# A latent-attention head loop on Trainium2: query tiles in falling order, fillers spread, mask joined with the maximum

## The edit

Query tiles of a head go in falling order of their keys. The projections and the value matmuls are placed anew, the latter cut into pieces that may lie in different units. The mask is now a wide array `future` (zeros, then the negated diagonal mask) and one operation adds it to the whole score tile and reduces; for that the queries are negated and scaled in advance through `q_norm_g`, so that a minimum takes the place of the maximum and needs no scaling behind it. The first group's transposed probabilities get buffers of their own; one of them takes the room of `gate_row`, whose two rows are therefore loaded after the head loop.

```diff
-ORDER = [4, 5, 6, 7, 0, 1, 2, 3]
+ORDER = [7, 6, 5, 4, 3, 2, 1, 0]
...
 def parts_at(h, n):
 
     parts = []
-    if n == 1 and h % 2 == 0 and h:
-        parts += [("v", h // 2, 0), ("v", h // 2, 2)]
+    if h % 2 == 0 and h:
+        parts += {1: [("v", h // 2, 0)], 4: [("v", h // 2, 2)]}.get(n, [])
     if h + 1 < NH:
-        if n == 3:
-            parts += [("k", h + 1, 1)]
-        if n == 4:
-            parts += [("q", h + 1, 1)]
-        if n == 5 and h % 2:
+        parts += {2: [("q", h + 1, 1)], 3: [("k", h + 1, 1)], 6: [("k", h + 1, 0), ("q", h + 1, 0)]}.get(n, [])
+        if n == 7 and h % 2:
             parts += [("v", (h + 1) // 2, 4), ("v", (h + 1) // 2, 6)]
-        if n == 6:
-            parts += [("k", h + 1, 0), ("q", h + 1, 0)]
     return parts
+
+
+def values_at(h, n):
+
+    pieces = []
+    if h % 2:
+        pieces += {0: [(h - 1, 0, 0, 2)], 1: [(h - 1, 0, 2, 4)], 4: [(h, 1, 0, 4)], 5: [(h, 1, 4, 8)]}.get(n, [])
+    else:
+        if n == 0 and h:
+            pieces += [(h - 1, 0, 0, 4)]
+        pieces += {5: [(h, 1, 0, 4)], 7: [(h, 1, 4, 8)]}.get(n, [])
+    return pieces
...
+def bank_of(part):
+    return 2 + (PART_NO[part] - 1) % 4 if part in FIRST_PARTS else PART_BANK[part[0], part[2]]
+
+
+def last_in_bank(part):
+
+    return max([PART_NO[p] for p in PART_NO if PART_NO[p] < PART_NO[part] and bank_of(p) == bank_of(part)], default=0)
...
+        probsT_first = [at("probsT_first", 21504, QG, HALF, dt=F32R)[:], at("probsT_first_lo", GATE_AT, QG, HALF, dt=F32R)[:]]
+
+        future = at("future", future_at, NT, P)
+
+        def probs_of(n, group):
+            return probsT[n] if group else probsT_first[n]
...
-                    for n in (1, 2):
-                        sp.dma_start(mod_row[1][:, 2 - n, :], mod_rows[1, n].partition_broadcast(P)).then_inc(row_in, 16)
+                    for n, dst in enumerate((gate_row[:, 0, :], mod_row[1][:, 1, :], mod_row[1][:, 0, :], gate_row[:, 1, :])):
+                        sp.dma_start(dst, mod_rows[1, n].partition_broadcast(P)).then_inc(row_in, 16)
...
                 nc.scalar.activation(probs[u % 2][:, 0:w], banks(2 * (u % 2))[:, 0:w], ACT.Exp, bias=sm[:, 4 + u % 4:5 + u % 4],
-                                     scale=ATTN_SCALE, accum_out=sm[:, 8 + u % 4:9 + u % 4]).then_inc(e_ok, 1)
+                                     scale=-1.0, accum_out=sm[:, 8 + u % 4:9 + u % 4]).then_inc(e_ok, 1)
...
-                ch(V.tensor_tensor(s[:, i * P:n], s[:, i * P:n], causal[:], ALU.add))
-                ch(V.tensor_reduce(sm[:, 12 + u % 2:13 + u % 2], s[:, 0:n], AX_X, ALU.max))
-                V.tensor_scalar(sm[:, 4 + u % 4:5 + u % 4], sm[:, 12 + u % 2:13 + u % 2], -ATTN_SCALE, None, ALU.mult).then_inc(nb_ok, 1)
+                V.tensor_tensor_reduce(s[:, 0:n], s[:, 0:n], future[:, NT - 1 - i:, :].rearrange("p t n -> p (t n)"), 1.0, -NEG, ALU.add, ALU.min,
+                                       sm[:, 4 + u % 4:5 + u % 4]).then_inc(nb_ok, 1)
...
+            dve.wait_ge(a_R, NT)
+            dve.wait_ge(part_ps, len(FIRST_PARTS) + 1)
+            ch(V.memset(future[:, 0:NT - 1, :], 0.0))
+            ch(V.tensor_scalar(future[:, NT - 1, :], causal[:], -1.0, None, ALU.mult))
...
-                if no >= 2:
-                    pe.wait_ge(part_lo, no - 1)
+                pe.wait_ge(part_lo, 1 + last_in_bank(part))
...
-                for j in range(QG * (group + 1)):
+                for j in range(j0, j1):
...
-                if n == 0 and h:
-                    output(h - 1, 0, last_v)
-                if n == QG:
-                    output(h, 1, last_v)
+                for piece in values_at(h, n):
+                    values(*piece, last_v)
```

More of the change, by code:

```diff
@@ L113, in splits_at @@
         return [("kq", h + 1)]
-    if n == 2 and h % 2 == 0 and h + 2 < NH:
+    if n == 5 and h % 2 == 0 and h + 2 < NH:
         return [("v", h // 2 + 1)]
@@ L157, in build_trunk @@
         gainc = sb("gainc", 4, KD)
-        gate_row = sb("gate_row", 2, D)
         scratch = sb("scratch", D)
@@ L192, in at @@
             return nc.alloc_sbuf_tensor_at(name, [P, *shape], dt, offset=base + 4 * (offset + X_SIZE))
+        future_at = 23552
+        GATE_AT = (room - 2 * D) // 8 * 8
+        gate_row = at("gate_row", GATE_AT, 2, D)
         xr = at("xr", -X_SIZE, NT, D)
@@ L510, in _ @@
                 sp.dma_start(w_uqr_raw[:, k], uq[:, k, :, NOPE:]).then_inc(aw_in[2], 16)
-            for n in (0, 3):
-                sp.dma_start(gate_row[:, n // 3, :], mod_rows[1, n].partition_broadcast(P)).then_inc(row_in, 16)
             for i in range(NT):
@@ L905, in part_high @@
                 act_e.wait_ge(part_ps, no + 1)
-                src = ps[:, 2 + (no - 1) % 4 if part in FIRST_PARTS else PART_BANK[kind, at0], :]
+                src = ps[:, bank_of(part), :]
                 if kind == "v":
@@ L1011, in probs_high @@
                 act_e.wait_ge(pT_ps, u + 1)
-                nc.scalar.activation(probsT[0][:, 0:i + 1, i % QG * P:(i % QG + 1) * P], banks(4)[:, 0:w].rearrange("p (k n) -> p k n", n=P),
+                nc.scalar.activation(probs_of(0, i // QG)[:, 0:i + 1, i % QG * P:(i % QG + 1) * P], banks(4)[:, 0:w].rearrange("p (k n) -> p k n", n=P),
                                      ACT.Copy).then_inc(pT_h, 1)
@@ L1025, in _ @@
                         part_high(part)
-                    if n == 0 and h:
-                        keep_output(h - 1, 0)
-                    if n == QG:
-                        keep_output(h, 1)
+                    for owner, group, j0, j1 in values_at(h, n):
+                        if j1 == QG * (group + 1):
+                            keep_output(owner, group)
                     probs_high(u - 1)
@@ L1054, in _ @@
             dve.wait_ge(vec_ok, 1)
+            ch(V.tensor_scalar(col("q_norm_g", 0, 3), col("q_norm_g", 0, 3), -ATTN_SCALE, None, ALU.mult))
             def normalise(dst, i):
@@ L1634, in probs_low @@
                 dve.wait_ge(pT_h, u + 1)
-                hi, lo = (probsT[n][:, 0:i + 1, i % QG * P:(i % QG + 1) * P] for n in range(2))
+                hi, lo = (probs_of(n, i // QG)[:, 0:i + 1, i % QG * P:(i % QG + 1) * P] for n in range(2))
                 V.tensor_tensor(lo, banks(4)[:, 0:(i + 1) * P].rearrange("p (k n) -> p k n", n=P), hi.bitcast(F32), ALU.subtract).then_inc(pT_l, 1)
+            dve.wait_ge(a_R, NT)
+            dve.wait_ge(part_ps, len(FIRST_PARTS) + 1)
+            ch(V.memset(future[:, 0:NT - 1, :], 0.0))
+            ch(V.tensor_scalar(future[:, NT - 1, :], causal[:], -1.0, None, ALU.mult))
             for u in range(UNITS + 1):
@@ L2001, in project @@
                 kind, owner, at0 = part
-                no = PART_NO[part]
-                if no >= 2:
-                    pe.wait_ge(part_lo, no - 1)
+                pe.wait_ge(part_lo, 1 + last_in_bank(part))
                 pe.wait_ge(split_l, SPLIT_NO["v" if kind == "v" else "kq", owner])
-                dst = ps[:, 2 + (no - 1) % 4 if part in FIRST_PARTS else PART_BANK[kind, at0], :]
+                dst = ps[:, bank_of(part), :]
                 if kind == "v":
@@ L2075, in probs_T, with values @@
                 last.then_inc(pT_ps, 1)
-            def output(h, group, last_v):
+            def values(h, group, j0, j1, last_v):
                 pe.wait_ge(pT_l, NT * h + NT - QG * group)
                 done = 2 * h + 1 - group
-                if done:
+                if done and j0 == 0:
                     pe.wait_ge(o_ev, done)
                 pe.wait_ge(part_lo, PART_NO[last_v] + 1)
-                for j in range(QG * (group + 1)):
+                for j in range(j0, j1):
                     c = max(0, j - QG * group) * P
@@ L2086, in output @@
                     vh, vl = (t[:, j, h % 2 * P:(h % 2 + 1) * P] for t in v_two)
-                    ph, pl = (t[:, j, c:] for t in probsT)
+                    ph, pl = (probs_of(n, group)[:, j, c:] for n in range(2))
                     last = three(dst, vh, vl, ph, pl, j, QG * (group + 1))
-                last.then_inc(o_ps, 1)
+                if j1 == QG * (group + 1):
+                    last.then_inc(o_ps, 1)
             last_v = FIRST_PARTS[3]
@@ L2102, in _ @@
                     project(part)
-                if n == 0 and h:
-                    output(h - 1, 0, last_v)
-                if n == QG:
-                    output(h, 1, last_v)
+                for piece in values_at(h, n):
+                    values(*piece, last_v)
                 last_v = ([last_v] + [part for part in parts_at(h, n) if part[0] == "v"])[-1]
                 probs_T(u)
-            output(NH - 1, 0, last_v)
+            values(NH - 1, 0, 0, QG, last_v)
             pe.wait_ge(o_ev, 2 * NH)
```

## The computation

```python
cq = rms_norm(h @ w_dq[j], q_norm_g[j])
q = (cq @ w_uq[j]).reshape(Bsz, S, N_HEADS, QK_NOPE_DIM + QK_ROPE_DIM)      # 128 + 64
...
def one_block(args):                       # 128 queries, all 1024 keys
    qn_b, qr_b, qp = args
    s = (jnp.einsum("bqhd,bkhd->bhqk", qn_b, k_nope)
         + jnp.einsum("bqhr,bkr->bhqk", qr_b, k_rope)).astype(jnp.float32) * ATTN_SCALE
    s = jnp.where(k_pos[None, :] <= qp[:, None], s, NEG_INF)
    p = jax.nn.softmax(s, axis=-1).astype(v.dtype)
    return jnp.einsum("bhqk,bkhd->bqhd", p, v)
...
mix = mla_attention(q_nope, q_rope, k_nope, k_rope, v) @ w_o[j]
```

## The kernel as it stood

| | before |
|---|---|
| median of three runs | 2242.02 us |
| profiled execution: its own time | 2245.27 us |
| its span | 2243.5 us |
| tensor engine (matmul) busy | 1932.5 us, 86% |
| vector engine busy | 1398.3 us, 62% |
| scalar engine busy | 903.2 us, 40% |
| granted tensor clock, mean | 0.934 |
| stretch 1290 to 1330 us (head loop): PE, DVE, ACT busy of 40 us | 36.47, 25.09, 16.48 |
| stretch 1530 to 1568 us (last head): PE, DVE, ACT busy of 38 us | 27.08, 17.07, 11.34 |
| granted clock in those two stretches | 1.00, 0.79 |

### Its profile

How to read it: one execution, slowest core, us unless ns; L and a number is a source line. 1 busy time by engine, 2 the same in 40 slices (tenths; PEclk the granted TensorE clock), 3 DMA queues, 4 the chain that set the end, 5 groups by cost and what they waited for, 6 DMA issues and landing times. The chain is left out here.

```text
span 2243.5 us, 26855 instructions
## 1 busy us (share of the span) xinstructions
PE 1932.5 (86%) x9153; PEld 1515.7 (68%) x9154; DVE 1398.3 (62%) x2077; ACT 903.2 (40%) x1321; POOL 130.8 (6%) x180
## 2 busy tenths in 40 slices
PE   2999997897599999994777898997994899999980
PEld 2677797455488888882766676675453788888870
DVE  4787697235667876665445566664346566758775
ACT  4421122222357766653222343433011555647651
POOL 0000010002100000002210000000003000000005
PEclk9999998998799999997888899998996899999995
DMA  6687674013677877768200000003217475768877
GB/s 223 208 300 272 247 263 157 19 66 137 238 265 297 311 299 302 301 233 299 97 30 21 6 17 11 13 1 121 95 48 278 178 294 206 297 262 330 311 273 292
DMA packets 165901, 427.28 MB, mean 190 GB/s; under 512 B 15740, under 2 KB 33409, under 8 KB 165761
## 3 DMA queue, kind: packets, MB, share of 16 engines
q1 hardware_dynamic: 137116, 319.81, 39.0%
q10 hardware_dynamic: 15274, 54.63, 6.4%
q0 software_dynamic: 13440, 51.91, 6.4%
HBM read 347.10 MB, written 79.22 MB: 190 GB/s over the span
## 5 line engine op out<-in xcount | busy, mean ns | idle before, releaser
L1376 DVE TENSOR_TENSOR w_l<-raw,w_h 128x1024 fp32r<-128x1024 f32 x392 | 453.4, 1218 | 37.3 <-ACT w_h L809 35.8
L809 ACT ACTIVATE w_h<-raw 128x1024 fp32r<-128x1024 f32 x392 | 382.7, 1048 | 172.3 <-issue 86.5
L1676 PE MATMUL ps<-w_h,rowsT_h 128*128 128x512 f32 x768 | 306.1, 399 | 4.7 <-DVE rowsT_l L1421 4.7
L1676 PE MATMUL ps<-w_h,rowsT_l 128*128 128x512 f32 x768 | 301.6, 393 | 0.0
L1676 PE MATMUL ps<-w_l,rowsT_h 128*128 128x512 f32 x768 | 300.9, 392 | 0.0
L1676 PE MATMUL ps<-w_h,hidT_h 128*128 128x512 f32 x400 | 161.7, 404 | 12.2 <-DVE hidT_l L1425 12.2
L1676 PE MATMUL ps<-ring,hT_h 128*128 128x512 f32 x512 | 163.8, 401 | 7.2 <-DVE hT_l L1094 7.1
L1676 PEld LDWEIGHTS ps<-w_h,rowsT_h 128*128 128x128 f32 x768 | 145.5, 189 | 34.5 <-DVE rowsT_l L1421 5.5
L1676 PEld LDWEIGHTS ps<-w_h,rowsT_l 128*128 128x128 f32 x768 | 145.3, 189 | 31.5
L1676 PEld LDWEIGHTS ps<-w_l,rowsT_h 128*128 128x128 f32 x768 | 145.6, 190 | 29.1
L1676 PE MATMUL ps<-w_h,hidT_l 128*128 128x512 f32 x400 | 157.7, 394 | 0.0
(11 more groups left out here) (313 smaller groups left out, 3058.8 us busy)
## 6 DMA issues: line engine op xcount, KB each, us to landing
raw<-in_exp_w_gate SPq DMA_DIRECT2D x64, 1024.0 KB, 8.5
raw<-in_exp_w_up SPq DMA_DIRECT2D x64, 1024.0 KB, 7.6
raw<-in_exp_w_down SPq DMA_DIRECT2D x64, 1024.0 KB, 10.2
ada_t<-in_ada_wT SPq DMA_DIRECT2D x96, 512.0 KB, 5.3
rows<-sorted_rows ACTq DMA_DIRECT2D x52, 512.0 KB, 6.2
sorted_rows<-y_sb ACTq DMA_DIRECT2D x52, 512.0 KB, 6.8
sorted_rows<-rt POOLq DMA_DIRECT2D x8, 2240.0 KB, 9.7
xr<-in_x SPq DMA_DIRECT2D x16, 512.0 KB, 10.5
```

The lines of the kernel that those rows point to most:

```text
L809: nc.scalar.activation(part_h[n][:, c, :], raw[n][:, c, :], ACT.Copy).then_inc(m.hi[n], 1)
L1376: V.tensor_tensor(part_l[n][:, c, :], raw[n][:, c, :], part_h[n][:, c, :].bitcast(F32), ALU.subtract).then_inc(m.lo[n], 1)
L1676: return nc.tensor.matmul(dst, w, x, start=first, stop=last)
```

## Measured

The edit saved 1.5% of the run time.

The changed kernel takes 2210.69 us (median of four runs, 2208.84 to 2211.36) against 2242.49 us for the kernel before, timed beside it: a ratio of 0.9853, 95% interval 0.9839 to 0.9867, or 31.8 us less.

What follows compares the result with a forecast made beforehand. The head loop was taken as bound by the in-order tensor engine, waiting 33.6 us for probabilities' low parts; some 22 us go, about 1 us returns: 2242 - 21 = 2221 us, range 2212 to 2232.

Steps and rivals of the forecast that it cites:

- the gate rows: Two more rows loaded ahead of the first output tile; with a longer first chain, about 1 us set against the gain.
- a longer first chain: Head loop, falling tile order: a longer first chain, sharing the cost of about 1 us with the gate rows.
- The waits: Head loop, tensor engine waiting for low parts of transposed probabilities: of 33.6 us about 12 stay, 6 in the last head.
- some 91%: Share of the head loop, about 321 us long, in which the tensor engine was said to be busy.
- No tensor work is removed: Whole change: the tensor engine keeps all its work; the sum gave no saving for it.
- so it only helps the waits to vanish: Joining mask and maximum takes 295 and 154 ns off each of 64 chains, off the path where the filler covers it.
- the expectation that followed: New order and fillers with separate mask: fillers cover a chain some 0.35 us longer, so 2212 to 2219 us.
- The strongest way to slower: Wide tiles' chains outlast their fillers: joined operation twice as long per element, 36 us more, near 2262 us; slower 0.03.

## Afterwards

### Why the prediction was right in direction and waits, and wrong in size

The forecast was 2221 us (2212 to 2232): some 22 of 33.6 us of tensor-engine waits go, about 1 us comes back for the gate rows and a longer first chain, nothing else in the loop changes. The time measured is 2210.69 us. The gain of 31.8 us is 10.8 us more than the 21 us forecast: 7.6 us are busy time that the sum held fixed, some 1.5 us more idle time went than was forecast, 1 us is the term for the gate rows and the first chain, of which the trace shows nothing, and the 0.7 us left are less than two traces differ by.

**The main cause of the outcome.** The tensor engine issues its work in one order and was held up, at the widest query tiles and before value matmuls, by the vector and scalar chain (maximum, exponential, normalising, splitting). The new order with spread fillers and the shorter chain together take two thirds of those waits away: they fall from 33.6 to 10.5 us and all idle time in the head loop from 36.2 to 13.1 us. With it the same 1410 matmuls take 7.6 us less, because the engine spends less time at half its clock, mainly in the last head. The two together are 30.8 us in the traces; the medians differ by 31.8 us.

**The waits: right.** The forecast let 22 us of waits go and 12 stay, 6 of them in the last head. The idle time fell by 23.1 us; 10.5 us of waits for the probabilities' low parts stayed, 5.6 us of them in the last head. No wait stands before the first transposes, so the longer first chain cost nothing that the trace shows. The place of the fillers counts: with the falling order and the joined operation kept, but the value matmuls bunched again and two value projections in one unit, the kernel took 2225.04 us, 14.4 us more, and its loop was 12.3 us longer, all of it idle time. The forecast's busy share of "some 91%" holds for the loop without its last head; over the whole loop it was 286.56 of 322.80 us, 89%. The sum does not use it.

**The busy time: the step that failed.** "No tensor work is removed" was true, and its busy time was silently taken as fixed. The sum had no term for the clock, although the windows of before showed 0.79 for the last head. The 24 value matmuls of the last head took 7.06 us, the greater part of it at half clock; with spare matmuls, whose result nobody reads, put into the waits of that head in the kernel before, they took 4.86 us and the whole kernel 2234.95 instead of 2243.36 us, with work added. In the changed kernel the last head's loss has shrunk to its final 2 us. From windows of 5 us, (1 - clock) x busy gives 12.0 us lost in the loop before and 5.6 us after, 6.4 of the 7.6 us. Of these 6.4 us, 4.6 are the last head (5.4 us lost before, 0.8 after) and 1.7 the start of the loop (6.6 and 4.9 us); in between, from 1257 to 1520 us, the granted clock was 1.00 in both kernels. Why the clock came back sooner at the start is open: the engine was fully busy there in both, and no run took it apart.

The Trainium skill, "TensorE: Matmul & The Clock Gate", section "HAM oscillation — how this bites in real kernels", describes a kernel whose waits between groups of matmuls put the engine back to half clock again and again. The traces here agree in part: waits of 2.09 and 3.27 us stand ahead of stretches at 0.50, but in the kernel before a wait of 2.31 us and three of 2.01 us, all before the transposes of tile 7, left the clock at 1.00.

**The joined operation: the second step that failed.** The forecast held that its saving is off the path where the fillers cover the chain, "so it only helps the waits to vanish", and the expectation that followed gave the kernel without it 2212 to 2219 us. With the new order and fillers, but mask, maximum and scaling as three operations, it took 2230.83 us, 20.1 us more than the full change. The fillers were not long enough for the longer chain: waits of 1.5 to 2.1 us stood before the value matmuls of every head but the first, with 8.9 us more idle time in the loop in all, and behind four of these seven the clock fell to 0.50, with 12.0 us more busy time in the loop. The wait in the middle heads grew from 0.87 to 2.09 and from 0.60 to 1.53 us, by more than the 0.45 us that one chain is shorter; what makes it two to three times as much no run separates. With the joined operation alone, in the old order, the kernel took 2231.15 us, 12.2 us less than before. Each half is worth about 12 us alone; the 7.1 us that they give beyond their sum are the clock by the traces. Idle time does not add up to more (23.1 us less together, 14.2 and 11.5 us alone), but busy time does: 4.3 us more with the new order alone, 0.7 us less with the joined operation alone, 7.6 us less with both. Spare matmuls in the long waits of the kernel with the separate mask held it up too: its loop went from 312.9 to 305.5 us and the clock of its middle from 0.97 to 1.00, and the kernel took 2225.8 us; by the times alone that step is not certain.

**The strongest way to slower: it did not happen.** It had the joined operation at twice the time per element. It takes 1232 ns for 1024 columns where the reduction took 1225. Its price of 2262 us does not come out of its own term either: 36 us on top of 2221 us are 2257 us, and on top of 2242 us 2278 us.

**The gate rows: a term of 1 us that does not show where it was put.** The first use of a gate row stands 9.45 us behind the first output-projection matmul (1541.85 less 1532.40 us); before it was 9.41 us, and in both that operation waited for the tensor engine and not for the row. What follows the loop took 677.2 us against 675.3 us. Over the traces it took 674.5 to 677.2 us in the four kernels that load the rows late and 673.4 to 675.4 us in the three that load them early; so a cost of some 1 us further on is neither shown nor excluded.

What stays open are the parts outside the loop: its start lay between 1240.3 and 1245.4 us without regard to what was changed, and no run was made on that. Nor was the spread of the fillers tried in the old order of the tiles, so the share of the falling order by itself is not known.

### What to carry to other kernels

Where a tensor engine has waits of a microsecond or two, a change that removes them is worth more than their sum if the granted clock near them is below 1.00, and no more than their sum where it is 1.00: read the clock in short windows and price the matmuls behind the wait at both levels. Fillers and a shorter chain are one measure, not two: compare in each slot the engine's own work with the chain of the others, and a chain that overshoots by little costs the wait and the clock behind it. A chain operation that is "covered" is covered only by the margin of the slot with the least filler.

### What the runs showed of the hardware

- A wait of about 2 us between long busy stretches can be enough to lose the full clock, but not each time: of three like waits of 2.08 or 2.09 us, in the kernel with the new order and the separate mask, the twelve matmuls behind took 3.03 us in one head and 4.45 and 4.61 us in the others; in the kernel before, waits of 2.31 us and three times 2.01 us left the clock at 1.00. In the kernel with bunched fillers, waits of 0.75 and 0.87 us in head after head left it at 1.00 from 1257 to 1520 us.
- Work that nobody needs made a kernel faster: 42 spare matmuls, 0.34% less time (interval 0.20 to 0.48%). Part of it came behind the place where they stood: the stage after the loop started at 1.00 instead of 0.50, and its first 40 us held 111 matmuls instead of 106.
- The addition of the mask and a row minimum in one vector operation over PSUM cost 1232 ns at 1024 columns and 290 ns at 128, the time of the plain reduction, plus 141 ns to read the accumulator.
